# Delta rule's end: half of the second output job moved ahead of the last head norm's result

## What was changed

The first 24 products of job `wout` 1 (units 0 to 3, which need only the attention's rows) are issued by TensorE ahead of its wait for `df_low`; its other 24 stay behind job 0. For that the weights of job 1 are split sooner: ScalarE rounds them ahead of the last two head norms, VectorE makes the first half of the low part behind step 6 of the last recurrence and the second half where the whole split stood before.

```diff
@@ scalar
             def begin(n):
+                if STEPS[n] == ("job", "wout", 0, 0):
+                    return
                 if JOBS[n].w + 1 < len(PRODUCTS) and n not in SECOND:
                     split(JOBS[n].w + (2 if n in FIRST else 1))
@@ scalar, delta()
                     if p:
                         taken(p - 1)
+                split(JOBS[OUT1].w)
                 for q in (2, 3):
@@ vector
             def begin(n):
+                if STEPS[n] == ("job", "wout", 0, 0):
+                    split(JOBS[OUT1].w, 1)
+                    return
                 if JOBS[n].w + 1 < len(PRODUCTS) and n not in SECOND:
@@ vector, delta()
                     follow(3, i)
                     if i == 2:
                         gated(2)
+                    elif i == 6:
+                        split(JOBS[OUT1].w, 0)
                     elif i == 9:
                         normed(2)
@@ tensor
                     if st == ("job", "wout", 0, 0):
+                        ahead = JOBS[OUT1]
+                        pe.wait_ge(s["w_split"], 2 * ahead.w + 1)
+                        acquire(ahead)
+                        for m in range(2):
+                            for u in range(4):
+                                wh, wl = (t[:, ahead.w % 2, u * CW + P * m:u * CW + P * m + P] for t in (WH, WL))
+                                for x, (a, b) in enumerate(((wh, HH[:, u, :]), (wh, HL[:, u, :]), (wl, HH[:, u, :]))):
+                                    MM(bank[2 * (ahead.bank % 2) + m][:, :], a, b, start=u == 0 and x == 0, stop=False)
                         pe.wait_ge(s["df_low"], 4)
                         gemm(n, range(2, PARTS))
+                    elif n == OUT1:
+                        pe.wait_ge(s["w_split"], 2 * JOBS[n].w + 2)
+                        gemm(n, range(2, PARTS))
```

More of the change, by code:

```diff
@@ L684, in parts @@
             return [(jobs[x // PARTS], x % PARTS) for x in range(total * slot // slots, total * (slot + 1) // slots)]
+        OUT1 = STEPS.index(("job", "wout", 0, 1))
         def evacuated(*job):
```

## The program it belongs to

```python
# one chunk of 64 tokens after the other, for 8 heads of width 64
def step(state, xs):
    q_i, k_i, u_i, w_i, g_i, qk_i = xs
    v_new = u_i - w_i @ state
    o_i = (q_i * exp(g_i)) @ state + qk_i @ v_new
    state = state * exp(g_last) + k_dec.T @ v_new
    return state, o_i
...
o = _rmsnorm(o, norm_g) * silu(z)                     # norm of each head
y = concatenate([y_attn, y_delta], axis=-1) @ w_out   # (512 x 1024) @ (1024 x 1024)
x = x + g1 * y
```

## Baseline

| | |
|---|---|
| median of 3 runs | 2922.6 us (2922.0 to 2923.87) |
| profiled execution | 2923.53 us, span 2921.4 us |
| TensorE busy | 2781.4 us, 95% of the span |
| VectorE busy | 1452.7 us, 50% |
| ScalarE busy | 1138.1 us, 39% |
| chain that ended last | TensorE 84%, ScalarE 7%, VectorE 4% |
| mean granted clock of TensorE | 0.988 |

### Profiler output for the unedited kernel

How to read it: one execution, slowest core, us unless ns; L and a number is a source line. 1 busy time by engine, 2 the same in 40 slices (tenths; PEclk the granted TensorE clock), 3 DMA queues, 4 the chain that set the end, 5 groups by cost and what they waited for, 6 DMA issues and landing times.

```text
span 2921.4 us, 37305 instructions
## 1 busy us (share of the span) xinstructions
PE 2781.4 (95%) x15790; PEld 2228.8 (76%) x15790; DVE 1452.7 (50%) x1885; ACT 1138.1 (39%) x1397; POOL 226.1 (8%) x196
## 2 busy tenths in 40 slices
PE   6998889999999999999999999999999999999998
PEld 4876867888877777777778888777776777788886
DVE  6485656444465544445674443655443255643322
ACT  4375334222254533436442222444425454432222
POOL 0012300000021000011010000011000110100001
PEclk8999999999999999999999999999999999999999
DMA  6530024343321142222334333311231221322221
GB/s 248 201 143 24 4 74 166 143 150 131 137 101 58 38 169 80 96 93 74 110 138 149 144 142 136 127 57 66 98 114 43 78 71 46 115 87 101 96 96 54
DMA packets 46237, 306.72 MB, mean 105 GB/s; under 512 B 5455, under 2 KB 6351, under 8 KB 12792
## 3 DMA queue, kind: packets, MB, share of 16 engines
q1 hardware_dynamic: 44584, 296.95, 28.3%
q0 software_dynamic: 1488, 7.39, 0.7%
HBM read 302.21 MB, written 2.12 MB: 104 GB/s over the span
## 4 chain that ended last, share of the span: by engine, by line
PE 84%; ACT 7%; DVE 4%; issue 3%; DMA 1%; POOL 0%; SPq 0%; ACTq 0%; DVEq 0%
PE bank L2242 64%; PE bank L2176 5%; PE bank L2557 2%; PE bank L2227 2%; PE bank L2367 2%; PE bank L2577 2%; ACT WH L936 2%; DMA raw<-in_wstream_dram 1%; DVE WL L1516 1%; PE bank L2696 1%; PE bank L2568 1%; ACT L1037 1%; PE bank L2593 1%; ACT a_KS L1353 0%; PE bank L2691 0%
## 5 line engine op out<-in xcount | busy, mean ns | idle before, releaser
L2242 PE MATMUL bank<-HH,WH 128*128 128x512 f32 (+1 forms) x2240 | 903.2, 403 | 21.9 <-DVE WL L1516 10.6
L2242 PE MATMUL bank<-HL,WH 128*128 128x512 f32 (+1 forms) x2240 | 877.6, 392 | 0.0
L2242 PE MATMUL bank<-HH,WL 128*128 128x512 f32 (+1 forms) x2240 | 877.2, 392 | 0.0
L1516 DVE TENSOR_TENSOR WL<-raw,WH 128x2048 fp32r<-128x2048 f32 (+2 forms) x263 | 488.9, 1861 | 645.7 <-ACT WH L936 644.9
L936 ACT ACTIVATE WH<-raw 128x2048 fp32r<-128x2048 f32 (+3 forms) x223 | 395.7, 1774 | 335.5 <-PE bank L2242 315.2
L2242 PEld LDWEIGHTS bank<-HH,WH 128*128 128x128 f32 (+1 forms) x2240 | 421.9, 188 | 129.3 <-issue 19.5
L2242 PEld LDWEIGHTS bank<-HL,WH 128*128 128x128 f32 (+1 forms) x2240 | 422.2, 188 | 93.7 <-issue 7.9
L2242 PEld LDWEIGHTS bank<-HH,WL 128*128 128x128 f32 (+1 forms) x2240 | 421.5, 188 | 92.6
L2242 PE MATMUL bank<-AH,WH 128*128 128x512 f32 x492 | 191.4, 389 | 0.0
L2242 PE MATMUL bank<-AL,WH 128*128 128x512 f32 x492 | 191.4, 389 | 0.0
L2242 PE MATMUL bank<-AH,WL 128*128 128x512 f32 x492 | 191.4, 389 | 0.0
(11 more groups left out here) (390 smaller groups left out, 3523.8 us busy)
## 6 DMA issues: line engine op xcount, KB each, us to landing
raw<-in_wstream_dram SPq DMA_DIRECT2D x256, 1024.0 KB, 4.9
raw<-in_wstream_dram SPq DMA_DIRECT2D x24, 512.0 KB, 3.5
raw<-in_wstream_dram SPq DMA_DIRECT2D x12, 768.0 KB, 4.3
bgam<-in_consts_dram POOLq DMA_DIRECT2D x2, 1792.0 KB, 7.1
xT<-in_x_dram SPq DMA_DIRECT2D x2, 1024.0 KB, 8.3
out_dram<-ost SPq DMA_DIRECT2D x4, 512.0 KB, 2.7
toep<-bias_dram POOLq DMA_DIRECT2D x6, 256.0 KB, 4.0
ctab<-in_cond_dram SPq DMA_DIRECT2D x2, 512.0 KB, 4.4
```

What stands on the lines that cost most here:

```text
L1516: TT(WL[:, wi % 2, now], raw[:, j.load % RAW, now], WH[:, wi % 2, now].bitcast(F32), ALU.subtract).then_inc(s["w_split"], 2 if half is Non ...
L2242: last = MM(o[m][0:cw, :], a, b, start=j.first and u == 0 and q == 0, stop=j.last and u == j.units - 1 and q == 2)
```

## Timing with the edit

Change in run time: -0.31%.

| | before | after |
|---|---|---|
| median | 2922.38 us (7 runs) | 2914.28 us (7 runs) |
| lowest to highest | 2919.82 to 2924.36 us | 2909.91 to 2915.80 us |
| profiled span | 2921.4 us | 2911.2 us |
| mean granted clock | 0.988 | 0.991 |

The ratio is 0.9969, with a 95% interval of 0.9958 to 0.9981: 8.1 us less by the medians, and by the interval something between 5.5 and 12.3 us.

What follows compares the result with a forecast made beforehand. TensorE was taken to set the time. Filling the 5.02 us wait would finish the second job 7 us sooner; after a 1.7 us wait for the third job's weights about 5.2 us remain: 2917.4 us, range 2915.3 to 2919.5.

Steps and rivals of the forecast that it cites:

- The products fit the wait and the clock stays up there: Last head norm's wait: 24 second-job products run 398.9 to 404.3 at 2.4 GHz, the norm's result hardly waited for.
- The moved splits cost 0.2 us in the recurrence: Last recurrence: ScalarE's 1.9 us rounding has 2.68 us idle; VectorE's 1.2 us half meets 0.99 us idle, costing 0.2 us.
- The third job's weights hold TensorE for about 1.7 us: Before the third output job: weight split ends at 417.1, TensorE is ready at 415.5, so it waits about 1.7 us.
- In all 5.2 us up to the third job: Up to the third output job: it starts at 417.2 instead of 422.4, so about 5.2 us remain as gain.
- later jobs shift with it: Behind the third job's start: later jobs move earlier by the same gain, about 5.2 us.
- the forecast range: Whole kernel: 2915.3 to 2919.5 us around 2917.4; within 0.2% 0.67, faster by over 0.2% 0.30, slower 0.03.

## Afterwards

### Why the prediction was right in its place and too small in all

The main cause of the gain that is shown: 24 products of the second output job run where TensorE waited 5.02 us for the last head norm. From the end of that norm's ones-product to the third job's first product the changed kernel takes 17.97 to 17.99 us in three traces, and the kernels that leave the wait 23.41 to 23.64 us in four: 5.5 us less. Throwaway products in the wait bring that stretch to 21.62 us, so 1.85 us of the 5.5 are the clock kept up, less a short overrun of these products, and the other 3.6 are the moved work. The splits in their new place without the products gave a ratio of 1.0002 (0.9990 to 1.0013), with the wait of 5.02 us back. The rest of the measured 8.1 us goes, by the traces, with the granted clock in the 2470 us behind, which the prediction had as unchanged.

Point by point:

- The products fit the wait and the clock stays up there: right. They took 5.46 us, the 24 behind them 5.45 us where they had needed about 7.7, and the granted clock of the stretch was 1.00 instead of 0.85. The 5.02 us run from the end of the ones-product at 398.9 us, not from its start as the prediction's words have it; its sum counted from 398.9.
- The moved splits cost 0.2 us in the recurrence: with the splits moved and nothing else they cost 0.05 us. ScalarE's rounding was hidden; VectorE's 1.22 us filled the idle time and pushed the correction hardly at all.
- The third job's weights hold TensorE for about 1.7 us: 1.64 us. VectorE still needed 7.0 us from the first job's eviction to the end of that split, with an adaLN chunk between; so of the 5.45 us by which the second job became shorter, 1.64 went into this wait.
- In all 5.2 us up to the third job: 5.5 us from the end of the ones-product on, and 4.0 us with the recurrence of the traced execution counted in (41.0 against 37.0 us).
- Not foreseen: in both traces of the changed kernel the clock fell early in the recurrence, and it took 19.0 us and not 17.5. With 14 more products ahead of the third job, well behind the recurrence, the same program ran it in 17.55 us, so the program up to there doesn't bring it each time; what does is open. Over recurrence, wait and the third and fourth job the gain is therefore 3.8 us in the two traces with the drop (58.9 against 62.7 us) and would be 5.3 us without it (57.4, put together with 17.55 us for the recurrence).

The step that failed is "later jobs shift with it": that all behind the third job lasts as long as before, and that the kernel before is one number. The measured 8.1 us is more than the stretch gave. In the first pair of traces the last 2470 us, the same program, are 8.3 us shorter, with 17.0 us at 1.2 GHz instead of 35.1; 5.6 of these 8.3 us arise between the same two weight roundings, at 801 and 1060 us of the kernel before, where the granted clock was 0.97 before and 1.00 after. Across eight traces of six programs this part goes from 2467.2 us (14.8 us at 1.2 GHz) to 2477.3 us (35.1 us), which is 0.50 us for each us at the low clock between these two (10.1 over 20.3; a line through all eight gives 0.45); with half of its low-clock time taken off, each comes to between 2457.5 and 2460.6 us.

That the forecast range was 4.2 us wide was also wrong: the kernel before, unchanged, went from 2911.5 to 2928.3 us in 73 runs, a spread that three runs between 2922.0 and 2923.9 didn't show.

What the change does to the later clock is open. Over all runs the mean is 2920.5 us for the kernel before (73 runs) and 2913.2 us for the changed one (15 runs), 7.4 us less. Of these, 3.8 to 5.3 us are shown at their place; 2.1 to 3.6 us are left, and by the traces they go with a higher granted clock (a mean of 0.9907 in the 15 runs and of 0.9886 in 66 of the 73; the wait itself, with 6.8 us at 1.2 GHz, is part of that difference). For some of it chance would do: 12 more runs of the kernel before, unchanged, had a mean 3.4 us below its other 61. But all 15 runs of the changed kernel were under 2916 us, and 11 of the 73 before.

That a mere shift of the later work brings it is neither shown nor excluded. One product that delays the later work of the kernel before by 0.23 us left 35.1 us at 1.2 GHz in its trace. 14 products put ahead of the third job of the changed kernel cost 4.4 us in the mean, close to the 4.2 us by which their stage grew, but with 35.2 us at 1.2 GHz in the trace and a mean granted clock of 0.9897.

One thing sorts the eight traces, 350 us ahead of the change. In the four with 30.2 to 35.2 us at 1.2 GHz in the last part, the clock first fell 25.3 to 25.9 us after the start of the execution; in the four with 14.8 to 24.6 us it first fell at 26.8 to 27.8 us. The first four are two traces of the kernel before and the two with a delay, the other four the two of the changed kernel, the one with throwaway products and the one with the splits alone. So the later clock may be decided in part by how an execution begins; eight traces are too few to show that, and they don't say why all 15 runs of the changed kernel came out well.

### What to carry to other kernels

Where an engine waits for a chain of small operations on others, look for work whose inputs are already there, and price it in two parts: the idle time that it fills, and the clock that TensorE keeps. Then ask what the next job needs; here its weights came 1.64 us late, since their split stands behind an eviction and a chunk of other work. And before a gain of some microseconds is read from one pair of traces, take the granted clock of every long stretch in which the program is the same: that part alone differed by 8.3 us here.

### What the hardware showed that was not expected

The time of one unchanged program goes with its mean granted clock: of the 66 runs of the kernel before that were taken with their clock beside these experiments, 26 had 0.988 and a mean of 2922.2 us, 10 had 0.991 and a mean of 2913.6 us. The clock fell at the same few places of the program, where TensorE had idle time, but not in every execution at each of them: near 838, 858 and 1015 us in both traces of the kernel before, and at none of these in the one with the splits alone.

The Trainium skill ("TensorE: Matmul & The Clock Gate", "What's actually happening") says that the activity window behind the clock is free-running and doesn't start anew with the kernel, so that one kernel shows different numbers of slow products from run to run. The traces fit that: in the same program the first fall of the clock came 25.3 to 27.8 us after the start, and the unchanged kernel took 2911.5 to 2928.3 us. The same page ("Terms") puts the loss at the throttled time times one less the ratio of the clocks, half of it at 1.2 GHz. The 0.45 to 0.50 us of the long last part agree. Around the wait it is less: 6.8 us at 1.2 GHz stood there, and the products behind it lost 2.3 us (7.7 us against 5.4).
